# A decoder layer's first chunk: value and logit sums taken in four steps, as pairs of modulation panels arrive

## The chip, the cores and the metric

The kernel runs on the eight cores of one Trainium2 chip. Each core works on one sample of a batch of eight, with its own copy of every weight, and the cores exchange nothing. The time is the device time of the slowest core, in microseconds (us). A core has TensorE (matmuls and transposes, results in the eight banks of PSUM), VectorE, ScalarE, GpSimd and SyncE. Each runs its own program strictly in order and meets the others through semaphores. Transfers are issued from two places here: GpSimd issues the weights (they are cast from float32 to bfloat16 on the way), SyncE issues the activations. In the rows of the profile PE is TensorE's matmuls, PEld its weight loads, DVE is VectorE, ACT is ScalarE, POOL is GpSimd and SP is SyncE.

## What is computed

One sample is 2048 tokens of 1024 channels. The part that matters here is the head of the layer:

```
mod = silu(c) @ w_ada + b_ada                 # 6 vectors of 1024: sh1, sc1, g1, sh2, sc2, g2
h   = rmsnorm(x, norm1_g) * (1 + sc1) + sh1   # (2048, 1024)
proj = h @ w_in                               # q | k | v | forget logits | x_in | B | C
```

After that come forgetting attention over eight heads, a short gated convolution, an output projection, and a convolutional feed-forward block. The vectors sh1 and sc1 are needed before any projection can begin: each is 1024 long, and its 1024 by 1024 share of `w_ada` has to be loaded and multiplied first.

## The kernel before

The tokens are handled in tiles of 128 (16 tiles) and chunks of 512 (4 chunks). `build_sequence` writes one list, `SEQ`, of units of work with planned times. Every engine walks the same list and executes the units that concern it, so the planned times set the order on each engine, and semaphores set when things really happen. Chunk 0 is special, because at its start the weights are still on their way.

The units of the start are these.

- `me i` (TensorE, line 578): panel i of `w_ada`, 128 by 8 by 256, times silu(c); it gives two columns of modulation for each of 128 partitions. `mm i` (VectorE, line 834) adds the bias. The panels come in the order 4, 5, 6, 7 (the scale sc1), 0, 1, 2, 3 (the shift sh1), then the rest of the modulation much later. After the fourth panel line 838 makes A1 = (1 + sc1) * norm1_g. In the same units VectorE copies the constant rows that attention needs into KPAD and QPAD (lines 822 and 823).
- `ns t` (ScalarE, lines 707 to 712): sum of squares of tile t and its inverse root. `xn t` (VectorE, line 851): the normalised tile in bfloat16. `nb t` (TensorE, line 589): its eight transposes into one PSUM bank. `ev t` (VectorE, line 876) or `ea t` (ScalarE, line 720): the bank is read back in eight pieces, and each is scaled by A1 and shifted by sh1 into HT, the transposed input of all projections. For tiles 0 to 3 these wait for all eight panels.
- `v t`, `fg`, `qk n`, `cx/cc/cb j` (TensorE, line 565): projections of eight matmuls each over the eight 128-channel columns of HT: values of tile t, forget logits, keys (n = 4 to 7) and queries (n = 0 to 3), and the three parts of the gated convolution for channel group j.
- `vc` copies values out of PSUM (VectorE, 881). `fe` is the exponential and logarithm of the forget logits (ScalarE, 729 and 731), `f1`, `f2`, `f3` their running sum in parts (VectorE, 889 to 912).
- For each key or query group: `sq` squares it (ScalarE, 742), `fin` sums over the head (TensorE, 600), `rl` is the logarithm and exponential (ScalarE, 750 and 752), and `kd` (VectorE, 943) or `qm` (VectorE, 931) multiplies.
- The convolution of group j: `xs` (ScalarE, 759), `cz` (VectorE, 954 to 957), `ct` (VectorE, 965 to 971), `bs` (ScalarE, 766), `cm` (GpSimd, 1106). XS and AV are single buffers, so group j+1 waits for `cm j`.

GpSimd issues the eight panels, then w_v, w_k, the four panels of w_c, and w_q, all in its first ten microseconds (lines 1062 to 1070). SyncE issues two small tables, tiles 0 and 1 of x into the two X buffers (line 1176), and later each tile t + 2 once tile t has been read (line 1185). Tile 4 also waits until w_v has landed (line 1184).

TensorE's order in chunk 0 is `v0` to `v3`, `nb4`, `fg`, `qk4`, `qk5`, `fin4`, `qk6`, `fin5`, `nb5`, `qk7`, and so on; `projection_units` and `tensor_order` write it. A planner (`_take`) hands out PSUM banks, and `FREED` holds the wait before a bank is used again. `n_ev` counts the pieces of HT that must be in place.

Of the kernel before, what the change touches and what calls it, by code (L numbers as in the profile page):

```python
# [32 lines left out]
    "v_set", "v_oh", "v_gqk", "v_me", "v_a1", "v_xn", "v_ev", "v_v", "v_f", "v_qc", "v_k", "v_q", "v_z", "v_conv", "v_md", "v_a2",  # L33
# [97 lines left out]
def tensor_order():  # L131

    order = []
    for tc in range(4):
        extra = {}
        if tc == 0:
            extra[0] = [("na", 4)]
        if tc < 3:
            for k, n in enumerate((3, 7, 10, 14) if tc == 0 else (1, 4, 7, 10)):
                t = 4 * (tc + 1) + k  # L140
                if tc:
                    extra[n] = [("na", t)]
# [12 lines left out]
        order += merge(proj, attention_units(tc - 1), 1.1) if tc else proj  # L155
# [36 lines left out]
def build_sequence():  # L192
# [92 lines left out]
def n_ev(t):  # L285


    return 8 * (t // 2 + 1) if t < 4 else 16 + 8 * (t - 3) if t < 8 else 48 + 8 * (t // 4 - 1)
# [54 lines left out]
for _u in SEQ:  # L343
# [52 lines left out]
def build_nc():  # L396
# [12 lines left out]
    with (  # L409
# [101 lines left out]
        PANELS = [4, 5, 6, 7, 0, 1, 2, 3] + list(range(8, 24))  # L511
# [5 lines left out]
        def tile_of(t):  # L517

            return X[t % 2] if t < 16 else X5[t % 4]

        def tensor_program(pe):
# [4 lines left out]
            def projection(u, part):  # L526
# [41 lines left out]
            for u in SEQ:  # L568
# [12 lines left out]
                elif u[0] == "nb":  # L581
# [8 lines left out]
                    ins.then_inc(s["pe_tr"], 1)  # L590
                elif u[0] == "h":
# [96 lines left out]
        def scalar_program(act):  # L688
# [3 lines left out]
            for u in SEQ:  # L692
                if u[0] == "ns":
                    t = u[1]
                    if t < 16:
                        act.wait_ge(s["d_x%d" % (t % 2)], 16 * (t // 2 + 1))
# [16 lines left out]
                elif u[0] == "ea":  # L713
                    t = u[1]
                    act.wait_ge(s["pe_tr"], t + 1)
                    act.wait_ge(s["v_me"], 8)
                    act.wait_ge(s["v_a1"], 1)
                    P = bank(BANK["nb", t]).bitcast(BF16)
                    for c in range(8):
                        act.activation(out=HT[0][:, c, t * 128:(t + 1) * 128], in_=P[:, c * 128:(c + 1) * 128], func=AF.Identity,  # L720
                                       scale=A1[:, c:c + 1], bias=MODFM[:, c:c + 1]).then_inc(s["a_ev"], 1)
# [87 lines left out]
        def vector_program(dve):  # L809
# [15 lines left out]

            for u in SEQ:
                if u[0] == "mm":
                    i = u[1]
                    pn = PANELS[i]
                    if i == 0:  # L830
                        dve.memset(VONES, 1.0).then_inc(s["v_oh"], 1)
                    constant_rows(i)
# [34 lines left out]
                elif u[0] == "ev":  # L867
# [189 lines left out]
        def gpsimd_program(pool):  # L1057
# [111 lines left out]
        def sync_program(sp):  # L1169
# [163 lines left out]
```

## Time and profile before

| what | us |
|---|---|
| median of three runs | 968.37 |
| lowest and highest | 966.52, 969.49 |
| profiled execution, device time | 968.96 |
| its span on the slowest core (core 1) | 967.2 |
| spans of the eight cores | 962.2 to 967.2 |

The profile page gives TensorE as busy for 866.4 us of the span (90%), VectorE for 543.8, ScalarE for 464.6 and GpSimd for 181.1. The span runs from the first to the last instruction of the core; the device time is 1.8 us more. All positions below are microseconds from the start of the span. The head of the kernel, before the dense part begins, is the stretch from 0 to about 100 us.

### The profile page before, as it was taken

Reading aid. Unit: us, or ns where it says so; the run is one execution under the profiler, and the core shown is the slowest. Engines: PE = TensorE matmul, PEld = TensorE weight load, DVE = VectorE, ACT = ScalarE, POOL = GpSimd, SP = SyncE. Lnnn points to the kernel's source line nnn. Section 1 sums busy time; section 2 is a strip of 40 time slices with the busy share of each in tenths; the row PEclk is TensorE's granted clock in tenths of the full one; section 3 lists DMA queues with packets and bytes.
Section 4 is the critical chain, followed back from the end, with each engine's and each line's share of the span. In section 5 each row is a group of like instructions: output and inputs, shape, how many; then the busy total and the mean of one; then the engine's idle time right before and its main releaser. Section 6 shows DMA issues by size and latency. Waiting matters only on the chain.

```text
span 967.2 us, 14697 instructions; the slowest of 8 cores (962.2 to 967.2 us)
## 1 busy us (share of the span) xinstructions
PE 866.4 (90%) x4448; PEld 401.0 (41%) x4448; DVE 543.8 (56%) x742; ACT 464.6 (48%) x686; POOL 181.1 (19%) x218
## 2 busy tenths in 40 slices
PE   1289869787989897999999999999999999999998
PEld 1234424343434343444444444444444444444443
DVE  4547645653474344324256788884356778778322
ACT  2334566576677776888723445454113434434000
POOL 3001032013102621000002332330001332331000
PEclk9989989999999999999999999999999999999999
DMA  8998375372301211955547877761686444331232
GB/s 163 185 201 171 55 125 92 47 137 43 52 23 55 67 45 43 209 161 148 159 121 188 161 131 118 122 114 36 189 217 148 70 69 85 66 65 23 91 126 88
DMA packets 54651, 106.63 MB, mean 110 GB/s; under 512 B 28592, under 2 KB 29872, under 8 KB 54192
## 3 DMA queue, kind: packets, MB, share of 16 engines
q0 software_dynamic: 13968, 47.73, 30.5%
q1 hardware_dynamic: 40608, 57.96, 21.1%
q8 instruction: 39, 0.64, 0.3%
q14 instruction: 36, 0.29, 0.1%
HBM read 129.29 MB, written 16.78 MB: 151 GB/s over the span
## 4 chain that ended last, share of the span: by engine, by line
PE 66%; DVE 11%; issue 9%; DMA 6%; ACT 6%; POOL 1%; DVEq 0%; ACTq 0%; POOLq 0%; SPq 0%
PE ps L666 23%; PE ps L565 16%; PE ps L683 16%; PE ps L632 5%; PE ps L649 4%; DMA arena<-w_v 4%; DVE arena L1021 3%; DMA arena<-x 2%; DVE arena L1024 2%; ACT arena L774 2%; DVE arena L919 1%; ACT arena L707 1%; DVE arena L931 1%; DVE arena L876 1%; ACT arena L750 1%
## 5 line engine op out<-in xcount | busy, mean ns | idle before, releaser
L666 PE MATMUL ps<-arena 128*128 128x512 bf16 x1408 | 307.3, 380 | 4.9 <-DVE arena L865 2.8
L565 PE MATMUL ps<-arena 128*128 128x512 bf16 x1056 | 273.6, 395 | 28.1 <-DVE arena L919 16.1
L666 PEld LDWEIGHTS ps<-arena 128*128 128x128 bf16 x1408 | 137.7, 98 | 172.9 <-issue 9.2
L565 PEld LDWEIGHTS ps<-arena 128*128 128x128 bf16 x1056 | 101.9, 101 | 154.1 <-issue 55.9
L774 ACT ACTIVATE arena<-ps 128x1024 bf16<-128x1024 f32 (+2 forms) x160 | 140.1, 895 | 51.0 <-PE ps L636 28.1
L683 PE MATMUL ps<-arena 128*128 128x512 bf16 x704 | 152.3, 379 | 0.9 <-DVE arena L1024 0.9
L1021 DVE SCALAR_TENSOR_TENSOR arena<-ps,arena 128x1023 f32<-128x1023 f32 x88 | 112.6, 1279 | 64.9 <-POOL arena L1134 32.5
L1024 DVE SCALAR_TENSOR_TENSOR arena<-ps,arena 128x1022 f32<-128x1022 f32 x88 | 112.8, 1282 | 9.2
L803 ACT ACTIVATE arena<-ps,arena 128x1024 f32<-128x1024 f32 x88 | 96.1, 1108 | 41.8 <-PE ps L666 41.6
L683 PEld LDWEIGHTS ps<-arena 128*128 128x128 bf16 x704 | 68.8, 98 | 84.1 <-issue 1.3
L632 PE MATMUL ps<-arena 128*128 128x512 bf16 (+1 forms) x320 | 90.5, 354 | 9.3 <-ACT arena L774 8.3
L649 PE MATMUL ps<-arena 128*128 128x512 bf16 (+1 forms) x320 | 85.4, 351 | 0.0
L807 ACT ACTIVATE arena<-arena 128x1024 f32<-128x1024 f32 x44 | 46.5, 1058 | 75.2 <-DVE arena L1024 74.6
L707 ACT ACTIVATE arena<-arena 128x1024 bf16<-128x1024 f32 x32 | 33.7, 1054 | 69.5 <-DMA arena<-x1d 35.0
L1062 POOL DMA_DIRECT2D arena<-w_up x44 | 25.0, 568 | 212.8 <-PE ps L666 190.8
L851 DVE TENSOR_SCALAR arena<-arena 128x1024 bf16<-128x1024 f32 x32 | 24.1, 752 | 66.9 <-ACT arena L712 49.9
L1159 POOL TENSOR_TENSOR arena<-arena 128x1024 bf16<-128x1024 f32 x20 | 47.0, 2351 | 77.5 <-DVE arena L1024 77.5
L802 ACT ACTIVATE arena<-ps 128x2 f32<-128x2 f32 x44 | 7.6, 173 | 96.1 <-PE ps L666 96.1
L1051 DVE TENSOR_TENSOR arena<-ps,arena 128x512 f32<-128x512 f32 x32 | 22.0, 688 | 53.7 <-PE ps L683 53.6
L632 PEld LDWEIGHTS ps<-arena 128*128 128x128 bf16 x320 | 30.3, 99 | 43.9 <-issue 19.5
L1011 DVE TENSOR_TENSOR arena<-ps,arena 128x512 f32<-128x512 f32 x32 | 21.5, 686 | 43.8 <-PE ps L565 40.1
L649 PEld LDWEIGHTS ps<-arena 128*128 128x128 bf16 x320 | 30.4, 99 | 33.5 <-issue 2.4
(89 smaller groups left out, 634.6 us busy)
## 6 DMA issues: line engine op xcount, KB each, us to landing
arena<-w_up POOLq DMA_DIRECT2D x44, 512.0 KB, 6.4
arena<-x SPq DMA_DIRECT2D x32, 512.0 KB, 5.3
arena<-w_ada POOLq DMA_DIRECT2D x24, 512.0 KB, 8.7
arena<-x1d SPq DMA_DIRECT2D x24, 512.0 KB, 5.4
x1d<-arena SPq DMA_DIRECT2D x16, 512.0 KB, 3.2
out<-arena SPq DMA_DIRECT2D x16, 512.0 KB, 3.2
arena<-w_down POOLq DMA_DIRECT2D x22, 256.0 KB, 8.0
arena<-w_out SPq DMA_DIRECT2D x8, 512.0 KB, 3.9
```

The costliest lines, as they stand in the source:

```text
L565: ins = pe.matmul(bank(BANK[u]), lhs, rhs, start=kc == 0, stop=kc == 7)
L632: ins = pe.matmul(P[:, off:off + n], KPAD[:, h, kb * 128:(kb + 1) * 128], QPAD[:, h, q0:512], start=True, stop=kind == "f")
L649: ins = pe.matmul(A[:, q0:512], VT[kb][:, h // 2, c0:c0 + 128], PT[i % 3][:, off:off + n], start=kb == 4 * tc, stop=i in GROUP_END and kb ...
L666: ins = pe.matmul(P[:, t2 * 512:(t2 + 1) * 512], UPAN[idx % 3][:, kc, gv * 128:(gv + 1) * 128], H2T[:, kc, hf * 1024 + t2 * 512:hf * 1024 ...
L683: ins = pe.matmul(bank(BANK["y", hf, g]), GT[j][:, t8 * 128:(t8 + 1) * 128], WDN[:, j, nh * 512:(nh + 1) * 512], start=j == 0, stop=j == N ...
L707: act.activation(out=SQJ, in_=tile_of(t), func=AF.Square, accum_out=SSQ[:, t:t + 1]).then_inc(s["a_ssq"], 1)
L774: act.activation(out=PT[i % 3][:, 0:width], in_=bank(BANK["s", i], 2)[:, 0:width], func=AF.Exp).then_inc(s["a_p"], 1)
L803: act.activation(out=AC[n % 4], in_=P, func=AF.Copy, scale=pk["fcw"][:, 3 * cc + 2:3 * cc + 3]).then_inc(s["a_sc"], 1)
L807: act.activation(out=AC[(2 * idx) % 4], in_=AC[(2 * idx) % 4], func=AF.Silu).then_inc(s["a_silu"], 1)
L1021: dve.scalar_tensor_tensor(out=ac[:, 1:1024], in0=P[:, 0:1023], scalar=pk["fcw"][:, 3 * cc + 1:3 * cc + 2], in1=ac[:, 1:1024], op0=ALU.mul ...
L1024: dve.scalar_tensor_tensor(out=ac[:, 2:1024], in0=P[:, 0:1022], scalar=pk["fcw"][:, 3 * cc:3 * cc + 1], in1=ac[:, 2:1024], op0=ALU.mult, o ...
L1159: pool.tensor_tensor(out=GT[j], in0=AC[(2 * idx) % 4], in1=AC[(2 * idx + 1) % 4], op=ALU.mult).then_inc(s["p_gt"], 1)
```

## The change

The panels of sc1 and sh1 now alternate (4, 0, 5, 1, 6, 2, 7, 3), so that after each two panels the scale and the shift of two of the eight channel columns are known. HT of chunk 0 is filled unmodulated: one copy per tile (`cp`), all four tiles. Then, pair by pair, one column is modulated in place by VectorE and one by ScalarE (`mo`), 512 tokens at once, and TensorE adds the two columns' share to the values of the four tiles and to the forget logits (`v0`, `f0`): five groups of two matmuls for each pair, in five PSUM banks that stay open. Tiles 2 and 3 of x get buffers of their own and are issued at the start. w_v is issued after the second panel instead of after the eighth. Tile 4 of x now waits for the last panel. The constant rows are units of their own (`cr`). In the order of chunk 0 the transposes of tiles 4 to 7 stand after `qk5`, `cb0`, `cb2` and `qk1`; they stood after `v3`, `qk6`, `cb1` and `qk1`.

```diff
-    main = [group(("v", 4 * tc + t4)) for t4 in range(4)] + [group(("fg", tc))]
+    main = [group(("v", 4 * tc + t4)) for t4 in range(4)] + [group(("fg", tc))] if tc else [[]] * 5
...
-            for k, n in enumerate((3, 7, 10, 14) if tc == 0 else (1, 4, 7, 10)):
+            for k, n in enumerate((6, 9, 11, 14) if tc == 0 else (1, 4, 7, 10)):
...
+    lands = (11.5, 16.0, 28.0, 32.0, 36.0, 40.0, 43.5, 47.0)
     for i in range(8):
-        put(9.0 + 4.1 * i, ("me", i), ("mm", i))
+        put(lands[i] + 0.2, ("me", i), ("mm", i))
+    for i in range(4):
+        put((33.0, 33.4, 41.0, 47.8)[i], ("mo", i))
+        for t in range(4):
+            put((34.0, 36.5, 44.0, 49.5)[i], ("v0", t, i))
+        put((34.0, 36.5, 44.0, 49.5)[i], ("f0", i))
...
-        put(40.0 + t // 2, ("ea" if t % 2 else "ev", t))
-    now = 45.0
+        put((17.0, 20.5, 28.0, 32.5)[t], ("cp", t))
+        put(51.5, ("vc", t))
+    for h in range(8):
+        put((7.0, 7.0, 18.0, 21.0, 21.0, 38.0, 42.0, 42.0)[h], ("cr", h))
+    now = 51.5
+    put(now, ("fe", 0))
+    put(now + 1.8, ("f1", 0))
+    put(now + 4.5, ("f2", 0))
+    put(now + 7.0, ("f3", 0))
...
-        PANELS = [4, 5, 6, 7, 0, 1, 2, 3] + list(range(8, 24))
+        PANELS = [4, 0, 5, 1, 6, 2, 7, 3] + list(range(8, 24))
...
+                elif u[0] in ("v0", "f0"):
+                    i = u[-1]
...
+                    pe.wait_ge(s["v_ev"], i + 1)
+                    pe.wait_ge(s["a_ev"], i + 1)
+                    for kc in (2 * i, 2 * i + 1):
...
+                        ins = pe.matmul(bank(BANK[key]), lhs, rhs, start=kc == 0, stop=kc == 7)
...
+                elif u[0] == "cp":
+                    t = u[1]
+                    dve.wait_ge(s["pe_tr"], t + 1)
+                    dve.tensor_copy(out=HT[0][:, :, t * 128:(t + 1) * 128],
+                                    in_=bank(BANK["nb", t]).bitcast(BF16).rearrange("p (a b) -> p a b", b=128)).then_inc(s["v_cp"], 1)
+                elif u[0] == "mo":
+                    c = 2 * u[1]
+                    dve.wait_ge(s["v_cp"], 4)
+                    dve.wait_ge(s["v_me"], c + 2)
+                    dve.wait_ge(s["v_a1"], u[1] + 1)
+                    dve.tensor_scalar(out=HT[0][:, c, :], in0=HT[0][:, c, :], scalar1=A1[:, c:c + 1], scalar2=MODFM[:, c:c + 1],
+                                      op0=ALU.mult, op1=ALU.add).then_inc(s["v_ev"], 1)
...
             for i in range(8):
+                if i == 2:
+                    pool.dma_start(out=WV, in_=Dm["w_v"]).then_inc(s["d_wv"], 16)
                 pool.dma_start(out=WADA[i], in_=Dm["w_ada"][PANELS[i]]).then_inc(s["d_ada%d" % i], 16)
-            pool.dma_start(out=WV, in_=Dm["w_v"]).then_inc(s["d_wv"], 16)
...
-            for t in range(2):
-                sp.dma_start(out=X[t], in_=Dm["x"][rows(t), :]).then_inc(s["d_x%d" % t], 16)
+            for t in range(4):
+                sp.dma_start(out=tile_of(t), in_=Dm["x"][rows(t), :]).then_inc(s["d_x2" if t == 2 else "d_x3" if t == 3 else "d_x%d" % t], 16)
...
                     if t == 2:
-                        sp.wait_ge(s["d_wv"], 16)
+                        sp.wait_ge(s["d_ada7"], 16)
                     sp.dma_start(out=X[t % 2], in_=Dm["x"][rows(t + 2), :]).then_inc(s["d_x%d" % (t % 2)], 16)
```

The scalar program has the same `mo` for the odd column (an Identity activation with A1 as scale and the shift as bias).

## Rows read from the trace of the kernel before

**Rows 1.** The page: share of the chain that ended last, by line.
```profile
PE ps L666 23%; PE ps L565 16%; PE ps L683 16%; PE ps L632 5%; PE ps L649 4%; DMA arena<-w_v 4%; DVE arena L1021 3%; DMA arena<-x 2%; DVE arena L1024 2%; ACT arena L774 2%; DVE arena L919 1%; ACT arena L707 1%; DVE arena L931 1%; DVE arena L876 1%; ACT arena L750 1%
```

**Rows 2.** The chain of waits, 0 to 112: start, length, what.
```profile
5.90 39.92 DMA arena<-w_v
...
46.36 17.78 DMA arena<-x
```

**Rows 3.** Waits of SyncE's queue, 0 to 80: total, times, longest.
```profile
SPq L1184 <- DMA arena<-w_v: 16.5, 1, 16.5
```

**Rows 4.** Windows: length, busy us (instructions) by engine, granted clock, DMA share, GB/s.
```profile
41.00:46.00 5.00, 0.21 (x8) 0.13 (x5) 4.31 (x18) 3.98 (x12) 0.04 (x1) 1.00 1.01 162
46.00:51.70 5.70, 5.53 (x14) 1.98 (x15) 0.87 (x2) 1.74 (x5) 2.01 (x3) 1.00 1.03 175
51.70:56.00 4.30, 4.27 (x20) 1.77 (x18) 0.00 (x0) 0.00 (x0) 0.00 (x0) 1.00 0.99 203
56.00:60.70 4.70, 0.03 (x1) 0.06 (x2) 1.03 (x2) 1.65 (x4) 0.00 (x0) 0.77 1.04 208
60.70:65.30 4.60, 4.60 (x17) 2.15 (x18) 3.54 (x11) 1.01 (x2) 0.00 (x0) 0.50 1.00 182
```

**Rows 5.** Timeline, TensorE: start, length, line, count, idle before and its releaser.
```profile
40.65 0.57 PE L578 MATMUL ps<-arena 128*128 128x1 bf16 x16 [3.89 <-DMA arena<-w_ada]
...
46.17 9.80 PE L565 MATMUL ps<-arena 128*128 128x512 bf16 x32 [4.96 <-DVE arena L876]
...
60.67 1.01 PE L589 MATMUL ps<-arena 128*128 128x128 bf16 x8 [4.71 <-DVE arena L851]
...
99.98 0.38 PE L600 MATMUL ps<-arena 128*128 128x512 bf16 x1 [1.45 <-ACT arena L742]
```

**Rows 6.** Timeline, ScalarE.
```profile
57.66 1.06 ACT L707 ACTIVATE arena<-arena 128x1024 bf16<-128x1024 f32 x1 [9.93 <-DMA arena<-x]
...
64.28 1.06 ACT L707 ACTIVATE arena<-arena 128x1024 bf16<-128x1024 f32 x1 [4.79 <-DMA arena<-x]
...
66.05 0.69 ACT L729 ACTIVATE arena<-ps,arena 128x512 f32<-128x512 f32 x1
...
67.46 0.58 ACT L742 ACTIVATE arena<-ps 128x512 bf16<-128x512 f32 x1
...
74.41 0.60 ACT L742 ACTIVATE arena<-ps 128x512 bf16<-128x512 f32 x1
74.91 0.68 ACT L750 ACTIVATE arena<-ps,arena 128x512 f32<-128x512 f32 x1
...
76.22 0.58 ACT L759 ACTIVATE arena<-ps 128x512 f32<-128x512 f32 x1
```

**Rows 7.** Timeline, VectorE.
```profile
77.20 2.85 DVE L943 TENSOR_TENSOR arena<-ps,arena 64x512 bf16<-64x512 f32 x4
80.08 0.69 DVE L954 TENSOR_TENSOR arena<-ps,arena 128x512 f32<-128x512 f32 x1
...
85.71 0.69 DVE L954 TENSOR_TENSOR arena<-ps,arena 128x512 f32<-128x512 f32 x1 [2.29 <-ACT arena L759]
...
89.05 2.10 DVE L876 TENSOR_SCALAR arena<-ps,arena 128x128 bf16<-128x128 bf16 x8
...
97.80 0.69 DVE L954 TENSOR_TENSOR arena<-ps,arena 128x512 f32<-128x512 f32 x1 [2.29 <-ACT arena L759]
```

**Rows 8.** Groups by line and shape, VectorE, 0 to 300: count, busy, mean ns.
```profile
L865 DVE TENSOR_SCALAR arena<-arena 128x512 bf16<-128x512 bf16 x16 | 5.4, 411 | 0.0
```

**Rows 9.** Lines 1067 and 1070, the issues of w_k and w_q.
```profile
L1067 POOL DMA_DIRECT2D arena<-w_k x1: 604/604/604, 6.4 to 6.4; - x1
...
DMA to landing us min/median/max: 46.4/46.4/46.4
...
L1070 POOL DMA_DIRECT2D arena<-w_q x1: 547/547/547, 9.8 to 9.8; - x1
...
DMA to landing us min/median/max: 74.7/74.7/74.7
```

More of the change, by code:

```diff
@@ L285, in n_ev @@
 def n_ev(t):
[L288 removed]
+    return 4 + 8 * (t - 3) if t < 8 else 36 + 8 * (t // 4 - 1)
 def product_done(idx):
@@ L357 @@
     if _u[0] == "me":
-        _take(_u, _one(4, 5, 6, 7), [("v_me", _k)])
+        _take(_u, _one(2, 3), [("v_me", _k)])
     elif _u[0] == "nb":
         if _u[1] < 4:
-            _take(_u, _one(0, 1, 2, 3), [("a_ev", 4 * (_u[1] + 1))] if _u[1] % 2 else [("v_ev", n_ev(_u[1]))])
+            _take(_u, _one(0, 1), [("v_cp", _k)])
         else:
             _take(_u, _one(6, 7) if _phase == 3 else _misc, [("v_ev", n_ev(_u[1]))])
+    elif _u[0] == "v0" and _u[2] == 0:
+        _take(("v", _u[1]), _one(4, 5, 6, 7), [("v_v", _u[1] + 1)])
+    elif _u == ("f0", 0):
+        _take(("fg", 0), _one(0, 1), [("a_e", 1)])
     elif _u[0] == "v":
-        _take(_u, _misc, [("v_v", _k)])
+        _take(_u, _misc, [("v_v", _k + 4)])
     elif _u[0] == "fg":
-        _take(_u, _misc, [("a_e", _k)])
+        _take(_u, _misc, [("a_e", _k + 1)])
     elif _u[0] == "qk":
@@ L590, in tensor_program @@
                     ins.then_inc(s["pe_tr"], 1)
+                elif u[0] in ("v0", "f0"):
+                    i = u[-1]
+                    key = ("v", u[1]) if u[0] == "v0" else ("fg", 0)
+                    if i == 0:
+                        freed(key)
+                    if u == ("v0", 0, 0):
+                        pe.wait_ge(s["d_wv"], 16)
+                    if u == ("f0", 0):
+                        pe.wait_ge(s["p_wfg"], 1)
+                    pe.wait_ge(s["v_ev"], i + 1)
+                    pe.wait_ge(s["a_ev"], i + 1)
+                    for kc in (2 * i, 2 * i + 1):
+                        if u[0] == "v0":
+                            lhs, rhs = HT[0][:, kc, u[1] * 128:(u[1] + 1) * 128], WV[:, kc, 0:512]
+                        else:
+                            lhs, rhs = WFG[:, kc, :], HT[0][:, kc, :]
+                        ins = pe.matmul(bank(BANK[key]), lhs, rhs, start=kc == 0, stop=kc == 7)
+                    if i == 3:
+                        ins.then_inc(s["pe_v" if u[0] == "v0" else "pe_fg"], 1)
                 elif u[0] == "h":
@@ L695, in scalar_program @@
                     if t < 16:
-                        act.wait_ge(s["d_x%d" % (t % 2)], 16 * (t // 2 + 1))
+                        if t in (2, 3):
+                            act.wait_ge(s["d_x%d" % t], 16)
+                        else:
+                            act.wait_ge(s["d_x%d" % (t % 2)], 16 * (t // 2 + (0 if t >= 4 else 1)))
                     elif t < 24:
@@ L712, in scalar_program @@
                     act.activation(out=RSTD[:, t:t + 1], in_=RSTD[:, t:t + 1], func=AF.Exp, scale=-0.5).then_inc(s["a_rstd"], 1)
[L713 to L721, printed above, removed]
+                elif u[0] == "mo":
+                    c = 2 * u[1] + 1
+                    act.wait_ge(s["v_cp"], 4)
+                    act.wait_ge(s["v_me"], 2 * u[1] + 2)
+                    act.wait_ge(s["v_a1"], u[1] + 1)
+                    act.activation(out=HT[0][:, c, :], in_=HT[0][:, c, :], func=AF.Identity, scale=A1[:, c:c + 1],
+                                   bias=MODFM[:, c:c + 1]).then_inc(s["a_ev"], 1)
                 elif u[0] == "fe":
@@ L1174, in sync_program @@
             sp.dma_start(out=KB, in_=Dm["kb"]).then_inc(s["d_kb"], 16)
-            for t in range(2):
-                sp.dma_start(out=X[t], in_=Dm["x"][rows(t), :]).then_inc(s["d_x%d" % t], 16)
+            for t in range(4):
+                sp.dma_start(out=tile_of(t), in_=Dm["x"][rows(t), :]).then_inc(s["d_x2" if t == 2 else "d_x3" if t == 3 else "d_x%d" % t], 16)
             for u in SEQ:
-                if u[0] == "xn" and u[1] + 2 < NT:
+                if u[0] == "xn" and 2 <= u[1] and u[1] + 2 < NT:
                     t = u[1]
```

36 lines of the change are left out of this document (14 added, 22 removed), and 2 rows, old and new, of the table SEMS.

## The prediction

> **What bounds the kernel now.** I read the page's chain by line first: most of it is TensorE at dense work, but 4% is one transfer, w_v, and 2% transfers of x [rows 1]. The chain in order of time shows where they lie: w_v until 45.82 us, then x until 64.14 [rows 2]. So the first 64 us are a queue of transfers. The waits of SyncE's queue tie the two together: the load of tile 4 of x stood 16.5 us behind w_v [rows 3], though its buffer was free. The windows show the transfer engines full throughout (share 0.99 to 1.04 [rows 4]). TensorE's timeline shows what this costs: 32 matmuls from 46.17, nothing after them, then tile 4's transposes at 60.67, after 4.71 us idle for VectorE's `xn4` [rows 5], which waited for ScalarE and tile 4, read from 57.66 [rows 6]. ScalarE's and VectorE's timelines show who is last from there: ScalarE works in one string from tile 5 (64.28) to `xs0` (76.22) [rows 6], VectorE ends its last `kd` at 80.05 and starts the first `cz` at 80.08, and later `cz` follow at the pace of the single-buffered convolution [rows 7]. `fin0` at 99.98 still waits 1.45 us for ScalarE [rows 5]. Behind it everything is released by other work, nothing by a fixed arrival.
>
> **Transfers.** Ahead of the release of tile 4 the bytes are the same: tables, four tiles of x, eight panels, w_v. With the engines full [rows 4] the last of them lands when the last did, at 45.8 [rows 2]; it is now a panel and not w_v. Bounds: the last panel's 40.65 before [rows 5] and w_k's 6.4 + 46.4 = 52.8 [rows 9]. I take 45.8. Tile 4 is then released at the same time, beside the same w_k and w_c, and is read at 57.66, tile 5 at 64.28, as before. The four tiles issued at once only delay panels 0 and 1 and w_v, for which nothing on the path waits: pair 0 needs tile 3 transposed anyway.
>
> **The first sums.** Before, TensorE starts at 46.17 with 32 + 8 matmuls to do. Now, after 45.8: the panel's matmuls 0.57 [rows 5], bias about 0.2, `mo` 0.41 on VectorE [rows 8] and on ScalarE about 0.69 (`fe` has the same 128x512 [rows 6]), and hand-overs, so pair 3 starts at about 47.6. Ten matmuls remain. Matmuls ran at 4.27/20 = 0.214 us in the third window and at 5.53/14 = 0.395 in the second [rows 4], though its granted clock reads 1.00; in the fifth it reads 0.50, the 1.2 GHz level, so I allow twice 0.214 = 0.427: 4.3 us, ready at 51.9 at the latest. w_k lands at 52.8, so the values and logits are hidden under a transfer. `qk4` and `qk5` follow, 16 matmuls, 3.4 to 6.8 us, until 56.2 to 59.6.
>
> **Then TensorE waits again.** `fin4` needs `sq4`, which stands behind `ns4` on ScalarE; `ns4` takes 66.05 - 64.28 = 1.77 [rows 6], so until 59.4, and `sq` 0.5 (74.91 - 74.41). `nb4` needs `xn4`, as before at 60.67. The cover is 0.4 us for `fin4` and about 1 us more before ScalarE's string feels it. So `fg`, `qk4`, `qk5` (24 matmuls, 5.1 us) that stood behind `nb4` now stand before it.
>
> **What sets the end from 64.28.** ScalarE: `ns5` 1.77 to 66.05; then no `fe` (67.46 - 66.05 = 1.41 gone), `sq4`, `sq5`, `rl4` already done, and `ns6` moved behind `bs0`. Left are `sq6`, `rl5`, `sq7`, `rl6`, `xs0`, `rl7`; `rl` takes 76.22 - 74.91 = 1.31 [rows 6], `xs` 0.5. Sum 66.05 + 2 x 0.5 + 3 x 1.31 + 0.5 = 71.5. TensorE is ahead of it: `nb4` to 61.5, `qk6` at the low level to 64.9, `qk7` to 67.0, `cx0` to 69. VectorE then does `kd7`, half of 2.85 [rows 7], and starts `cz0` at about 73.2 against 80.08: 6.9 us earlier. Its backlog (`ev4` 2.1, `f2`, `kd4`, `xn5`, `f3`) ends by 68.3, when `kd5` becomes possible, so it hides there. `vc` and `f1` run before 57 in an idle VectorE (third window: 0 busy [rows 4]).
>
> **The convolution.** Unburdened, a group takes 85.71 - 80.08 = 5.63; the next two, with one `ev` of 2.10 and one `xn` among them, took (97.80 - 85.71)/2 = 6.05 each [rows 7]. Now `ev5`, `xn6` stand here too, beside `ev6`, `xn7`: two burdened groups of three become at most three. 3 x 6.05 = 18.15 against 17.72, at least 0.4 lost; I take 0.6. Bounds: 0 (both fit into the idle 2.29 before a `cz` [rows 7]) and 2.10 + 0.75, if none does. `fin0` comes 6.9 - 0.6 = 6.3 earlier, at 93.7.
>
> **Covers.** w_c and w_q: w_k lands at 52.8, w_q at 84.5 [rows 9], the four w_c between, evenly spaced at 59, 65, 72 and 78; needed now at 67, 73, 78, 84, and w_q at 89. Tiles 6 and 7 are issued when tiles 4 and 5 are normalised, as before. Nothing behind has a fixed time, so all of it moves. 968.96 - 6.3 = 962.7 for the profiled execution. The median lies 0.6 below it: 968.37 - 6.3 = **962.1**.
>
> **Rivals.**
>
> *The release slides.* Each us by which the last panel lands after 45.8 moves tiles 4 and 5, and so all, by 1 us. For: four tiles of x now share the first 20 us and the last small share of a transfer may lag. Against: the queue is full either way. With 1.5 to 5 us late: 963.6 to 967.1. With w_k's 52.8 it would be 969.1.
>
> *The pairs bring nothing ahead*, because TensorE meets their waits in order too late and does all 40 matmuls after 47.6: 5.7 us for 14, 5.6 for 26, 3.4 for `qk4`, `qk5`: `nb4` at about 62.6, 2 us late. 964.1. Against: each pair's panels land several us before the next pair's.
>
> *VectorE takes it back.* Every `ev` and `xn` in the convolution adds its whole length, 2 x (2.10 + 0.75) = 5.7: 6.9 - 5.7 = 1.2, 967.2, no change.
>
> *TensorE stays slow (the one that ends slower).* Its work from 47.6 to 60.7 is in pieces with gaps, and gaps cost it its clock: after 4.7 us idle the record reads 0.50 for 4.6 us [rows 4]. If it stays there until `qk1`, the 16 projections from `qk6` to `qk1` take 16 x 8 x 0.427 = 54.6 us from 61.5, plus 2: `fin0` at 118, 18 us later than before, 986. It decides once some 44 of these 128 matmuls are slow: 8 are counted already, TensorE would be through `qk1` at about 92.4, 1.3 ahead of ScalarE, and (6.3 + 1.3)/0.214 = 36 more use up lead and gain. Against: from 61.5 no long gap is left, and twice before it rose within 6 us of steady work [rows 4].
>
> On this the Trainium skill ("TensorE: Matmul & The Clock Gate", "A second HAM failure mode: psum-queue depth-cycling") says that a kernel whose groups go from bank to bank with short idles between can swing between the levels and pay again each time. By that rule the last rival would be the outcome; the rows so far bear it out only after real idles.
>
> **Chances.** Forecast 0.55, own range 960.5 to 964; still earlier release or less burden 0.08 (958.5 to 960.5); slide 0.17; no lead 0.05; VectorE takes it back 0.08; slow TensorE or a slide past w_k 0.07. The range 959 to 967 leaves out two in ten. What a measurement can tell is 0.3%, 2.9 us, so faster means below 965.5: 0.55 + 0.08 + 0.05 and half of the slide, 0.77. Same 0.17, slower 0.06.
>
> **What would show it.** Release: tile 4's load is issued at 46, `ns4` at 57.7, `ns5` at 64.3; later by d moves all by d. Sums: pair 3 at 47.6, `qk4` at 52.8 released by w_k, a gap ahead of `nb4` at 60.7. String: `cz0` at 73.2, `cz3` at 91.5, `fin0` at 93.7. Behind it: waits as before, every position 6.3 earlier. It is wrong if tile 4 lands elsewhere, if `cz0` is released by TensorE, or if the lead at `fin0` shrinks before chunk 1 ends.

## The result, and the profile after

The changed kernel takes 961.54 us (median of 4 runs, 960.85 to 961.86), the kernel before 968.87 (4 runs, 966.52 to 969.49): 0.9928 of it, 95% interval 0.9912 to 0.9945, so 7.3 us faster. The prediction was 962.1. The profiled execution took 961.86; its spans are 954.2 to 960.1 us. The page, of its slowest core (core 3):

```profile
PE ps L698 23%; PE ps L577 19%; PE ps L715 16%; PE ps L664 5%; PE ps L681 4%; DMA arena<-w_ada 4%; DVE arena L1064 3%; DMA arena<-x 2%; DVE arena L1067 2%; ACT arena L808 2%; ACT arena L742 1%; DVE arena L962 1%; PE ps L668 1%; ACT arena L820 1%; DVE arena L911 0%
```

Where w_v had 4% of the chain [rows 1], a panel of w_ada has 4%, and x still 2%: another transfer stands in the same place. The chain of waits of the same core shows it in order of time (start, length, what):

```profile
5.90 39.61 DMA arena<-w_ada
...
46.06 18.11 DMA arena<-x
...
64.31 1.16 ACT arena L742 x2
...
66.14 0.61 ACT arena L776
...
66.98 0.38 PE ps L632
67.36 2.69 PE ps L577 x8
```

The panel ends at 45.51 where w_v ended at 45.82, and x at 64.17 where it ended at 64.14 [rows 2] (those rows are of core 1, which was the slowest before). The release of tile 4 did not move; what stands behind it is shorter. TensorE's timeline on core 3 (start, length, line, count, idle before and its releaser) answers [rows 5]:

```profile
38.72 4.42 PE L620 MATMUL ps<-arena 128*128 128x512 bf16 x10 [2.22 <-DVE arena L884]
...
43.41 2.74 PE L620 MATMUL ps<-arena 128*128 128x512 bf16 x10
...
47.90 2.32 PE L620 MATMUL ps<-arena 128*128 128x512 bf16 x10 [0.98 <-ACT arena L754]
50.05 0.54 PE L590 MATMUL ps<-arena 128*128 128x1 bf16 x16
52.45 2.32 PE L620 MATMUL ps<-arena 128*128 128x512 bf16 x10 [1.85 <-ACT arena L754]
54.60 3.62 PE L577 MATMUL ps<-arena 128*128 128x512 bf16 x16
59.83 0.38 PE L632 MATMUL ps<-arena 128*128 128x512 bf16 x1 [1.61 <-ACT arena L776]
60.27 0.61 PE L601 MATMUL ps<-arena 128*128 128x128 bf16 x8
...
66.98 0.38 PE L632 MATMUL ps<-arena 128*128 128x512 bf16 x1 [2.43 <-ACT arena L776]
67.31 2.75 PE L577 MATMUL ps<-arena 128*128 128x512 bf16 x8
...
94.27 0.38 PE L632 MATMUL ps<-arena 128*128 128x512 bf16 x1
```

The reader is to see the four pairs (38.72 to 52.45), `qk4` and `qk5` at 54.60, done by 58.2, and then 1.61 us of idle ahead of `fin4`: TensorE still waits for tile 4, with `nb4` at 60.27 where it was at 60.67 or, on this core, 60.26 before. `fin0` is at 94.27; it was at 99.67 on this core.

The prediction's numbers were for core 1, so here are ScalarE's and VectorE's timelines of core 1 in the changed kernel, against [rows 6] and [rows 7]:

```profile
56.42 1.06 ACT L742 ACTIVATE arena<-arena 128x1024 bf16<-128x1024 f32 x1 [1.94 <-DMA arena<-x]
...
62.98 1.06 ACT L742 ACTIVATE arena<-arena 128x1024 bf16<-128x1024 f32 x1 [2.11 <-DMA arena<-x]
...
64.81 0.60 ACT L776 ACTIVATE arena<-ps 128x512 bf16<-128x512 f32 x1
...
68.39 0.58 ACT L793 ACTIVATE arena<-ps 128x512 f32<-128x512 f32 x1
```

```profile
71.82 0.69 DVE L997 TENSOR_TENSOR arena<-ps,arena 128x512 f32<-128x512 f32 x1
...
77.76 0.68 DVE L997 TENSOR_TENSOR arena<-ps,arena 128x512 f32<-128x512 f32 x1
...
83.45 0.69 DVE L997 TENSOR_TENSOR arena<-ps,arena 128x512 f32<-128x512 f32 x1 [2.29 <-ACT arena L793]
...
89.48 0.68 DVE L997 TENSOR_TENSOR arena<-ps,arena 128x512 f32<-128x512 f32 x1
```

From tile 5 (62.98) to `xs0` (68.39) ScalarE takes 5.4 us and not 11.9; `cz0` follows at 71.82 where it was at 80.08. What stood in that string before can be read beside [rows 6], from ScalarE of core 1 in the kernel before:

```profile
68.86 0.60 ACT L742 ACTIVATE arena<-ps 128x512 bf16<-128x512 f32 x1 [0.81 <-PE ps L565]
69.35 0.68 ACT L750 ACTIVATE arena<-ps,arena 128x512 f32<-128x512 f32 x1
...
70.80 0.60 ACT L742 ACTIVATE arena<-ps 128x512 bf16<-128x512 f32 x1
...
72.60 1.04 ACT L707 ACTIVATE arena<-arena 128x1024 bf16<-128x1024 f32 x1
```

Four pieces have left it: `fe` (66.05 to 67.46, 1.41 us), `sq4` and `sq5` with a wait of 0.81 for `qk5` between them (to 69.35, 1.89), `rl4` (to 70.80, 1.45) and the statistics of tile 6 (72.60 to 74.41, 1.81). They add up to 6.56 us. The first three left because TensorE did its work earlier; the fourth left because tile 6's place was moved.

Since one core is a small sample, this table holds the means over the eight cores of each profiled execution. "Tile 4" and "tile 5" are the starts of their statistics on ScalarE, "up" is the first matmul of the feed-forward block. Some executions run at a lower granted clock on some of the cores, whatever the kernel, so the times of e2, e4 and e9 leave out one execution each (1084 to 1100 us), and the kernel before, most of whose executions beside the experiments took 978 to 982 us in this way, is not used as their neighbour.

| kernel | us | tile 4 | tile 5 | nb4 | cz0 | cz3 - cz0 | fin0 | up |
|---|---|---|---|---|---|---|---|---|
| before | 968.87 | 57.37 | 63.89 | 60.38 | 79.82 | 17.73 | 99.72 | 483.10 |
| changed | 961.54 | 57.17 | 63.59 | 60.18 | 72.64 | 17.66 | 92.57 | 475.05 |
| changed, again (e5) | 961.98 | 56.79 | 62.94 | 59.80 | 71.86 | 17.65 | 91.69 | 473.91 |
| e1 order alone | 963.57 | 57.28 | 63.34 | 61.52 | 74.08 | 17.65 | 93.90 | 477.30 |
| e2 old order | 967.96 | 57.23 | 63.31 | 60.23 | 78.65 | 17.35 | 98.18 | 481.75 |
| e3 sums last | 962.56 | 57.95 | 62.97 | 60.95 | 72.33 | 17.66 | 92.16 | 475.15 |
| e4 tile 5 later | 963.29 | 57.23 | 66.52 | 60.24 | 73.51 | 17.67 | 93.36 | 476.20 |
| e6 release early | 958.64 | 55.17 | 60.15 | 58.62 | 69.94 | 17.66 | 89.78 | 471.29 |
| e7 the same, sums last | 961.54 | 58.95 | 63.29 | 61.95 | 73.27 | 17.66 | 93.10 | 474.85 |
| e8 pair 3 early | 961.87 | 56.88 | 63.34 | 59.89 | 72.23 | 17.66 | 92.07 | 474.34 |
| e9 release and pair 3 early | 957.37 | 53.69 | 59.98 | 58.13 | 69.45 | 17.65 | 89.28 | 472.70 |
| e10 release still earlier | 958.70 | 55.30 | 60.80 | 59.04 | 70.36 | 17.66 | 90.20 | 471.80 |
| e11 before, two edits | 960.37 | 52.24 | 61.96 | 60.11 | 71.44 | 17.66 | 91.27 | 473.56 |

Between the first two rows `fin0` comes 7.15 us earlier, `cz0` 7.18, tile 5 0.30. So 6.9 us lie between tile 5 and `cz0`, and 7.15 of the 7.3 measured are there by `fin0`. From `fin0` to "up" the cores need 382.5 in the mean (380.3 to 385.4) after 383.4 (381.5 to 385.7) before: what remains is within that spread.

e0 to e7 ran on one chip (number 7) and e8 to e11 on another (number 2). The changed kernel itself was repeated on chip 7 only (e5), so on chip 2 the nearest neighbour is e8, which differs from it by two moves and took 961.87. Differences between the two groups are between chips as well.

### The profile page after: what moved, and what is told of

It reads as the page before. It is cut to its first block, busy times and chain, and to the rows that moved or that the text cites. A ratio compares the mean times of both kernels' runs of the same rounds, so it can differ in the third digit from the quotient of the medians.

```text
span 960.1 us, 14730 instructions; the slowest of 8 cores (954.2 to 960.1 us)
## 1 busy us (share of the span) xinstructions
PE 863.3 (90%) x4448; PEld 400.2 (42%) x4448; DVE 545.3 (57%) x737; ACT 462.4 (48%) x674; POOL 182.4 (19%) x218
## 4 chain that ended last, share of the span: by engine, by line
PE 70%; DVE 8%; issue 8%; DMA 6%; ACT 5%; POOL 1%; ACTq 0%; DVEq 0%; SPq 0%; POOLq 0%
PE ps L698 23%; PE ps L577 19%; PE ps L715 16%; PE ps L664 5%; PE ps L681 4%; DMA arena<-w_ada 4%; DVE arena L1064 3%; DMA arena<-x 2%; DVE arena L1067 2%; ACT arena L808 2%; ACT arena L742 1%; DVE arena L962 1%; PE ps L668 1%; ACT arena L820 1%; DVE arena L911 0%
## 5 line engine op out<-in xcount | busy, mean ns | idle before, releaser
L698 PE MATMUL ps<-arena 128*128 128x512 bf16 x1408 | 307.3, 380 | 5.2 <-DVE arena L911 2.8
L577 PE MATMUL ps<-arena 128*128 128x512 bf16 x1016 | 260.4, 390 | 23.7 <-DVE arena L962 16.3
L698 PEld LDWEIGHTS ps<-arena 128*128 128x128 bf16 x1408 | 137.8, 98 | 173.2 <-issue 9.7
L577 PEld LDWEIGHTS ps<-arena 128*128 128x128 bf16 x1016 | 96.7, 100 | 141.9 <-issue 45.5
L715 PE MATMUL ps<-arena 128*128 128x512 bf16 x704 | 152.3, 379 | 0.8 <-DVE arena L1067 0.8
L715 PEld LDWEIGHTS ps<-arena 128*128 128x128 bf16 x704 | 68.8, 98 | 84.2 <-issue 1.3
L664 PEld LDWEIGHTS ps<-arena 128*128 128x128 bf16 x320 | 30.4, 99 | 43.1 <-issue 18.6
L1054 DVE TENSOR_TENSOR arena<-ps,arena 128x512 f32<-128x512 f32 x32 | 21.6, 686 | 43.5 <-PE ps L577 41.0
L681 PEld LDWEIGHTS ps<-arena 128*128 128x128 bf16 x320 | 30.4, 99 | 33.1 <-issue 1.8
```

The source lines that it names most:

```text
L577: ins = pe.matmul(bank(BANK[u]), lhs, rhs, start=kc == 0, stop=kc == 7)
L664: ins = pe.matmul(P[:, off:off + n], KPAD[:, h, kb * 128:(kb + 1) * 128], QPAD[:, h, q0:512], start=True, stop=kind == "f")
L681: ins = pe.matmul(A[:, q0:512], VT[kb][:, h // 2, c0:c0 + 128], PT[i % 3][:, off:off + n], start=kb == 4 * tc, stop=i in GROUP_END and kb ...
L698: ins = pe.matmul(P[:, t2 * 512:(t2 + 1) * 512], UPAN[idx % 3][:, kc, gv * 128:(gv + 1) * 128], H2T[:, kc, hf * 1024 + t2 * 512:hf * 1024 ...
L715: ins = pe.matmul(bank(BANK["y", hf, g]), GT[j][:, t8 * 128:(t8 + 1) * 128], WDN[:, j, nh * 512:(nh + 1) * 512], start=j == 0, stop=j == N ...
```

## The experiments

**e5, the changed kernel once more.**

> The changed kernel once more, unchanged, beside the runs of the kernel before on the same chip, so that the experiments have it as a neighbour. Every theory: 0.992 of the kernel before, 960.5 to 962.5, fin0 at 91.6 to 94.5 by core.

Measured 961.98 (960.97 to 962.17), `fin0` 90.8 to 93.2, on four cores a little earlier than expected. It is the neighbour for e1 to e7. In the mean of eight cores its `fin0` is 0.9 us earlier than in the first profile of the same kernel, so a difference of 1 us there says nothing. The kernel before, again:

> The kernel before once more, to see its head beside the others on the same chip. Every theory: fin0 at 99 to 100.5 by core.

Measured `fin0` at 99.1 to 100.3 on six cores, and at 102.9 and 103.4 on cores 0 and 1 (granted clock 0.955 over the span).

**e1, the order alone, in the kernel before.**

```diff
-            for k, n in enumerate((3, 7, 10, 14) if tc == 0 else (1, 4, 7, 10)):
+            for k, n in enumerate((6, 9, 11, 14) if tc == 0 else (1, 4, 7, 10)):
```

> The kernel before with one edit: tiles 4 to 7 are transposed at the places of the changed kernel (after qk5, cb0, cb2, qk1); panels, sums and transfers as before. Theory A (TensorE must wait for tile 4 anyway, what counts is how much work stands before that wait): the 40 first matmuls and qk4, qk5 run from 46.2 to about 61.5, fin4 and nb4 follow at about 61.6 to 62, one us after tile 4 is ready, then ScalarE's string from tile 5 (64.3) as in the changed kernel, less fe which still stands ahead of it. cz0 at about 74, 5 to 6 us faster than before, about 963.5. Theory B (the sums in pairs carry the gain): no more than 2 us faster, 967 or more.

Measured 963.57 (962.69 to 963.75). Theory A: 1.6 to 2 us short of the whole change, and `fin0` at 93.90, so 5.8 us of the 7.15 (of 8.0, if e5 is taken for the changed kernel). TensorE, slowest core (core 3):

```profile
45.02 14.71 PE L565 MATMUL ps<-arena 128*128 128x512 bf16 x56 [5.97 <-DVE arena L876]
60.75 0.38 PE L600 MATMUL ps<-arena 128*128 128x512 bf16 x1 [1.01 <-ACT arena L742]
```

All 56 matmuls (values, logits, `qk4`, `qk5`) run in one piece, and even so TensorE waits 1.01 us before `fin4`. What is still missing is shown by ScalarE of the same core:

```profile
67.69 0.69 ACT L750 ACTIVATE arena<-ps,arena 128x512 f32<-128x512 f32 x1 [0.63 <-DVE arena L943]
...
70.58 0.69 ACT L750 ACTIVATE arena<-ps,arena 128x512 f32<-128x512 f32 x1 [0.99 <-DVE arena L943]
```

`rl6` and `rl7` wait for VectorE's `kd`. VectorE has a backlog, because the value copies (`vc`, from 59.4) and the running sum (`f1`, from 61.2) stand behind `xn4` here, and in the changed kernel they are done before it. From tile 5 to `cz0` e1 needs 10.7 us in the mean and the changed kernel 9.05. `fe` itself is done by 60.0 here, ahead of tile 5, and is no part of that.

The edit moves the transposes of tiles 4, 5, 6 and 7 together. No run moves tile 4 alone, so how much of the 5.8 us is the work ahead of tile 4 and how much the 1.81 us of tile 6's statistics is not shown.

**e2, the old order in the changed kernel.**

```diff
-            for k, n in enumerate((6, 9, 11, 14) if tc == 0 else (1, 4, 7, 10)):
+            for k, n in enumerate((4, 7, 10, 14) if tc == 0 else (1, 4, 7, 10)):
```

The statistics of tile 4 follow `fe` directly, and `f1` goes ahead of `xn4`, so that the order can be met.

> The changed kernel with the transposes of tiles 4 to 7 back at the old places relative to the keys and the convolution: before qk4, after qk6, after cb1, after qk1. Sums in pairs, panels and transfers stay. Theory A: TensorE is done with the first sums at about 53 and then idles until tile 4 at about 60; qk4 and qk5 (3.4 us) and their squares come behind it, and ScalarE's string after tile 5 is longer by sq4, sq5, rl4: some 3.5 to 4.5 us slower than the changed kernel, 965 to 966. Theory B: within 1 us of the changed kernel, 961 to 962.5.

Measured 967.96 (967.45 to 969.60), 6.0 us slower than e5: the direction of A, but more than its 3.5 to 4.5. Nearly the whole gain is gone. TensorE, slowest core (core 6):

```profile
49.47 3.58 PE L620 MATMUL ps<-arena 128*128 128x512 bf16 x10 [1.85 <-ACT arena L754]
59.94 1.01 PE L601 MATMUL ps<-arena 128*128 128x128 bf16 x8 [6.88 <-DVE arena L897]
60.75 5.24 PE L577 MATMUL ps<-arena 128*128 128x512 bf16 x16
```

The sums are done at 53 and TensorE idles 6.88 us; then the 16 matmuls of `qk4` and `qk5` take 5.24 and not 3.62, at a granted clock of 0.69. The early sums are worth what TensorE finds to do with the time. What the expectation left out is tile 6, which is back ahead of `sq7`, and here has not yet landed (ScalarE, core 6):

```profile
71.15 1.06 ACT L742 ACTIVATE arena<-arena 128x1024 bf16<-128x1024 f32 x1 [1.23 <-DMA arena<-x]
```

That wait is 0.7 to 1.8 us long on all eight cores, and 1.8 us of statistics follow it.

**e3, all sums behind the last panel.**

```diff
-            put((34.0, 36.5, 44.0, 49.5)[i], ("v0", t, i))
-        put((34.0, 36.5, 44.0, 49.5)[i], ("f0", i))
+            put(49.5 + 0.1 * i, ("v0", t, i))
+        put(49.5 + 0.1 * i, ("f0", i))
```

> The changed kernel, but all four pairs' sums stand behind the last panel's matmuls on TensorE; columns are still modulated pair by pair. Theory A: 40 matmuls from about 48 (at the low clock at first, some 11 us) and qk4, qk5 end at about 62.5, fin4 and nb4 about 2 us later than in the changed kernel, and most of this is taken up before the convolution because tile 5 is read at 63 to 64.3 anyway: 0.5 to 2 us slower than the changed kernel, 962 to 963.5. Theory B: the whole lead of the first sums (about 6 us) is lost, 967 or more.

Measured 962.56 (961.00 to 962.98), `fin0` 92.16: 0.6 to 1 us slower by the median, with overlapping ranges, and no different at `fin0`. Theory B fell, and of A's 0.5 to 2 us it is the lower end that is left. TensorE, slowest core (core 7):

```profile
45.65 11.25 PE L620 MATMUL ps<-arena 128*128 128x512 bf16 x40
56.73 3.62 PE L577 MATMUL ps<-arena 128*128 128x512 bf16 x16
61.02 0.38 PE L632 MATMUL ps<-arena 128*128 128x512 bf16 x1 [0.67 <-ACT arena L776]
```

The sums overlap the modulation of the last pair and end at 56.7, and the idle before `fin4` shrinks to 0.67.

**e4, tile 5's statistics later.**

```diff
-                    extra[n] = [("nb", t)] + ([("na", t + 1)] if k < 3 else [])
+                    extra[n] = [("nb", t)] + ([("na", t + 1)] if k in (1, 2) else [])
+            if tc == 0:
+                extra[8] = [("na", 5)]
```

> The changed kernel with one edit: the statistics and normalisation of tile 5 stand after qk7 and fin6 in the planned order and not after nb4, so ScalarE squares qk6 and qk7 before it waits for tile 5. Theory C (from 64.3 on the string behind tile 5's landing sets the end, and TensorE's idle ahead of a fin costs it its clock on some cores): sq6, rl5, sq7 (2.3 us) leave the string, cz0 starts 1.5 to 2.5 us earlier, the idle of up to 2.4 us before the sums of qk6 and qk7 goes, fin0 at 89.5 to 91 on all cores, 959 to 960. Theory D (the single-buffered convolution or tile 6 is next and holds the end where it is): no change, 961 to 962.

Measured 963.29 (962.78 to 964.41): theory C fell, and D too, for it is 1.3 us slower than e5 by time and 1.7 by `fin0`. ScalarE, slowest core (core 1):

```profile
64.72 0.60 ACT L778 ACTIVATE arena<-ps 128x512 bf16<-128x512 f32 x1 [2.35 <-PE ps L579]
...
66.67 0.60 ACT L778 ACTIVATE arena<-ps 128x512 bf16<-128x512 f32 x1
67.16 1.05 ACT L744 ACTIVATE arena<-arena 128x1024 bf16<-128x1024 f32 x1
```

ScalarE now waits 2.35 us for TensorE, which does `qk6` slowly after its idle (3.02 us on this core, where the full clock gives 1.89). The string of ScalarE up to `xs0` has the same pieces as in the changed kernel, tile 5's statistics among them, and the same length: 5.6 us here, 5.4 on core 1 there. In the changed kernel it starts when tile 5 is read, at 63.6 in the mean (62.9 in e5); here it starts with `sq6` once `qk6` is done, at 64.0. So nothing left the string, and its start came later. Only core 4, whose TensorE kept its clock (`qk6` in 1.89 us), came out ahead of the same core in e5 (`fin0` 90.65 against 91.72).

**e6, tiles 4 and 5 released by the sixth panel.**

```diff
-                        sp.wait_ge(s["d_ada7"], 16)
+                        sp.wait_ge(s["d_ada5"], 16)
```

> The changed kernel, with tiles 4 and 5 of x released by the sixth modulation panel and not by the eighth (their buffers are free by then). Theory A (the landing of tiles 4 and 5 sets the head of the kernel): both land some 4 to 5 us earlier, by about 52 and 58, the last panel lands up to 5 us later, at about 49.5, its pair's sums end at about 54 to 55, qk5 at 58 to 59, and TensorE goes into fin4 and nb4 with little or no idle; nb4 at 59 to 60, qk6 at the full clock, no waiting for tile 5: cz0 2 to 4 us earlier than in the changed kernel, 957.5 to 960. Theory E (the transfers are one full queue, so what tile 4 gains the last panel loses one for one): no change or slower, 961 to 964.

Measured 958.64 (957.71 to 960.92), 3.3 us faster than e5; `fin0` in the mean came 1.9 us earlier than in e5, "up" 2.6. Theory A, except that the last panel landed only 1.0 us later than in e5 in the mean, and not up to 5. The chain of waits of its slowest core has its last long transfer before 21.6, one of x; then:

```profile
47.02 1.22 DVE arena L856
...
48.72 1.21 DVE arena L856
...
52.05 2.33 PE ps L620 x10
54.52 0.70 ACT arena L763
...
55.94 1.15 ACT arena L742 x2
```

Now the copies of constant rows (856), the last `mo`, pair 3 (620) and `fe` (763) set the time at which tile 4 (742) is dealt with. On none of the eight cores do the statistics of tile 4 or tile 5 wait for a transfer any more, where in the changed kernel both did on all eight. The arrival of these two tiles was the gate, and it was held back without need. The edit releases both, and which of the two counts for more is not separated.

**e7, the same with all sums last** (both diffs above).

> The previous kernel with all sums behind the last panel. Theory A (the pairs' lead is worth nothing while TensorE waits for tile 4, and is worth something once it does not): the 40 matmuls stand behind a panel that lands at about 49.5 and end at 60 to 62, qk5 at 64 to 65.5: nb4 4 to 6 us later than with the pairs, 961.5 to 965, so 3 to 5 us slower than the previous kernel. Theory F (the lead is worth nothing in any order, since low and full clock even it out): within 1 us of the previous kernel.

Measured 961.54 (959.61 to 962.17): 2.9 us slower than e6, at the lower edge of theory A; by `fin0` 3.3. F fell. Once tile 4 is not waited for, it pays to form the sums in pairs, against the same kernel with the sums last. Against the old way of forming them it pays less, as e11 will show.

**e8, pair 3 earlier.**

```diff
-        put((7.0, 7.0, 18.0, 21.0, 21.0, 38.0, 42.0, 42.0)[h], ("cr", h))
+        put((7.0, 7.0, 18.0, 21.0, 21.0, 38.0, 34.0, 34.0)[h], ("cr", h))
...
-    lands = (11.5, 16.0, 28.0, 32.0, 36.0, 40.0, 43.5, 47.0)
+    lands = (11.5, 16.0, 28.0, 32.0, 36.0, 40.0, 43.5, 43.6)
```

> The changed kernel with two places moved: the eighth panel's matmuls stand ahead of the third pair's sums, and the last two copies of constant rows stand in VectorE's idle stretch before 42 and not ahead of the last panels' bias. Pair 3 then starts 2 to 3.5 us earlier (48.5 to 50 and not 50.5 to 52.5). Theory A (tile 4's arrival is the gate and pair 3 has 1.6 to 2.7 us of cover before fin4): the idle before fin4 only grows, nothing else moves, within 1 us of the changed kernel, 961 to 962.5. Theory H (pair 3's lateness against the forecast is a loss): 2 to 3 us faster, 958.5 to 960.

Measured 961.87 (961.33 to 963.44): theory A. TensorE, slowest core (core 5):

```profile
46.13 4.48 PE L620 MATMUL ps<-arena 128*128 128x512 bf16 x20
52.41 3.61 PE L577 MATMUL ps<-arena 128*128 128x512 bf16 x16 [1.80 <-DMA arena<-w_k]
60.04 0.58 PE L632 MATMUL ps<-arena 128*128 128x512 bf16 x1 [4.01 <-ACT arena L776]
```

The sums end at 50.6; TensorE waits 1.80 us for w_k and then 4.01 for tile 4. On core 5 of the changed kernel `qk4` had followed the sums at 54.97. Nothing behind moved. On the other four cores (0, 1, 4 and 6) the sums ran more slowly (20 matmuls in 6.16 us on core 1) and `qk4` still followed them and not w_k.

**e9 and e10, early release with pair 3 earlier, and a release by the fifth panel** (e10: `d_ada4`).

> The same two moves in the kernel that releases tiles 4 and 5 by the sixth panel. Theory A (there the chain runs through the constant rows, the last bias, pair 3 and fe, no transfer): pair 3, and ScalarE's fe and statistics of tile 4 behind it, come 1.5 to 3 us earlier where the last panel has landed by 47; 1 to 2.5 us faster than that kernel, 956 to 957.5. Theory I (the last panel has not landed before pair 2 is done): within 0.7 us of it, 958 to 959.3.

> The previous kernel with the release by the fifth panel. Theory E (the queue is full; what tiles 4 and 5 gain beyond TensorE's need, the last panel loses): no better than the previous kernel, up to 2 us slower. Theory A, were arrival of tile 4 still the gate: 1 to 3 us faster than the previous kernel.

Measured 957.37 (956.94 to 959.53) and 958.70 (957.06 to 959.92). By time e9 is 1.3 us faster than e6, at the lower edge of theory A, but the ranges overlap and the chips differ. By `fin0` it is 0.5 earlier, within the 0.7 of theory I, and by "up" 1.4 later. So a gain of e9 over e6 is not shown, though tile 4's statistics came 1.5 us earlier. TensorE is then held by w_k on all eight cores (2.09 us of idle until 53.34 on the slowest core, 3.53 until 55.64 in e10), which neither theory had. For e10 theory E held as far as it was no faster.

The landings say what the earlier release cost (means of eight cores, against e8 on the same chip). In e9 tile 4 is issued 6.4 us earlier, at 38.6. The last panel lands 0.8 us later and w_k 2.5 us later. In e10 tile 4 is issued 9.6 us earlier, and the two land 2.3 and 3.4 us later. On chip 7 e6 against e5 shows the same as e9: issued 6.2 us earlier, and 1.0 and 2.2 us later.

**e11, two edits in the kernel before:** the order of e1, and

```diff
-                        sp.wait_ge(s["d_wv"], 16)
+                        sp.wait_ge(s["d_ada7"], 16)
```

> The kernel before with two edits: the order of the transposes of tiles 4 to 7 as in the changed kernel, and tile 4 of x released by the eighth panel (about 40.5) and not by w_v. No pairs, no panel order, no copies. Theory A: w_v lands up to 5 us later (about 50), its 40 sums end at about 61 and qk5 at 64.5 to 65, tile 4 and 5 are there, ScalarE's string starts by TensorE and not by tile 5: about as the kernel with early release and the sums last, 961 to 963.5. Theory J (the pairs are needed for any gain from the release): 965 or more.

Measured 960.37 (959.95 to 960.57), 0.6 below the range of theory A, and J fell. It is 1.5 us faster than e8 on the same chip, and 1.2 to 1.6 faster than the whole change on other chips. The expected delay of w_v did not come (it lands at 45.3 in the mean, as in the kernel before, at 45.4); w_k lands 0.8 us later. TensorE, slowest core (core 6):

```profile
46.12 13.97 PE L565 MATMUL ps<-arena 128*128 128x512 bf16 x54 [5.03 <-DVE arena L876]
59.92 0.38 PE L600 MATMUL ps<-arena 128*128 128x512 bf16 x1
```

The first sums start at 46.12, as in [rows 5], run without a gap into `qk5`, and `fin4` follows with no idle.

The fastest are e9 and e6, 957.4 and 958.6. e6 is 3.3 us better than the changed kernel on its chip, e9 4.5 better than e8 on its own, so both are better than both kernels. But e11, two edited lines in the kernel before, has most of that: e6 is 1.7 us ahead of it by the median, across chips and with overlapping ranges, and 1.5 by `fin0`. The two kernels also release tile 4 at different points. No run shows more than this for the pairs, the panel order, the copies and the new buffers of x.

## Why the prediction was right, and where a step missed

- **The release.** Said: the last transfer ahead of tile 4 lands at 45.8 as before, tile 4 is read at 57.66, tile 5 at 64.28. Core 3: 45.5, 57.27, 64.31. Core 1: 1.2 and 1.3 us earlier (56.42, 62.98). Mean of eight: 0.2 and 0.3 earlier. Right, and e6 shows that it was the gate.
- **Pair 3.** Said: starts at 47.6, ready at 51.9 at the latest, hidden under w_k, which releases `qk4` at 52.8. This step failed. It started at 50.51 on core 1 and 52.45 on core 3, and `qk4` followed it and not w_k. VectorE on core 3 shows why:

```profile
47.41 1.22 DVE L856 CAST arena<-arena 32x2048 bf16<-32x2048 f32 x1
...
49.12 1.22 DVE L856 CAST arena<-arena 32x2048 bf16<-32x2048 f32 x1
...
50.81 0.16 DVE L868 TENSOR_TENSOR arena<-ps,arena 128x2 f32<-128x2 f32 x1
...
51.52 0.41 DVE L884 TENSOR_SCALAR arena<-arena 128x512 bf16<-128x512 bf16 x1 [0.18 <-DVE arena L868]
```

  On VectorE two copies of constant rows stand in program order ahead of the last two panels' bias and end at 50.78. On TensorE pair 2's sums stand ahead of the last panel's matmuls, which so start at 50.05, 4.5 us after the panel has landed. The forecast counted from the panel's landing and forgot what is queued ahead. The miss cost nothing, for two reasons: ten matmuls took 2.32 us and `qk4`, `qk5` 3.62, the pace of the full clock and not the low one allowed for (10 matmuls took 3.29 on core 5); and the wait for tile 4 covered what was left (1.61 us on core 3, 2.71 on core 1). e8 takes the miss away and gains nothing, and on four of its cores shows the forecast's own picture, with w_k releasing `qk4` (at 52.4 on core 5).
- **24 matmuls before the wait.** Right in direction: e1 has 5.8 of 7.15 us by the order alone, e2 has 1.5 without it. But both edits move all four tiles, and e2's loss holds a wait for tile 6 of x. By the rows of the kernel before, 4.75 of the 6.56 us that left the string are `fe`, `sq4`, `sq5` and `rl4`, and 1.81 are tile 6's statistics, which the prediction had listed too.
- **The string behind tile 5.** Said: 73.2 - 64.28 = 8.9 us to `cz0`. Measured 8.84 on core 1 and 9.05 in the mean, where it was 15.9.
- **The convolution.** Said: 0.6 lost to `ev5` and `xn6`. Not lost: `cz0` to `cz3` takes 17.66 after 17.72 on core 1. Its groups took 5.94, 5.69 and 6.03: `ev5` and `xn6` fell into the first, `ev6` and `xn7` into the third, and the one between kept its idle of 2.29. The prediction read two burdened groups before; there was one. The groups took 5.63, 6.02 and 6.07, and only the second had an `ev` and an `xn`. So the additional `ev` and `xn` cost nothing in sum: the lower bound given was right, and the term was mis-sized by 0.6. Why the third group took 6.07 before, with neither in it, is left open.
- **The end.** `fin0` was said to come 6.3 earlier; it came 7.15 earlier in the mean. 0.6 of the difference is the convolution and 0.3 the release. On cores 3 and 5 it came only 5.4 and 5.0 earlier, and not as described: TensorE, and not ScalarE, is last there. Tile 5 came late there (64.3) and `qk6` was done early (1.89 us), so TensorE idled 2.43 us before a `fin`, and the next eight matmuls took 2.75 us on core 3 (granted clock 0.74 from 67 to 69.5) and 3.27 on core 5 (0.50). ScalarE's `xs0` then waited 0.33 and 0.91 us for TensorE, close to the sign by which the prediction said it would be wrong. On the others `qk6` was slow (3.16 on core 1, granted clock 0.57 from 60.2 to 63.2), tile 5 came at 63.0 to 63.9, and the idle was at most 0.64.
- **The rivals.** "The pairs bring nothing ahead" is half true: they do run ahead, but e3 shows that in this kernel their lead buys at most 1 us. The priced 2 us late did not come either: in e3 `nb4` is 0.8 to 1.2 us later. "The release slides" stayed within 1.3 us of its place. "VectorE takes it back" did not happen.
- **TensorE stays slow.** It did not: granted clock 0.97 from 70 to 94 on core 3, 1.00 on the others. What it did behind its idles on cores 3 and 1: after 3.62 us of work and 1.61 idle it was still at full pace; after 2.43 and 2.71 idle it was not. The length of the idle alone does not sort the cases: in e6 on core 5 the 16 matmuls of `qk4` and `qk5` took 5.30 us after 2.13 idle, in e9 on core 1 they took 3.61 after 2.55. The Trainium skill ("TensorE: Matmul & The Clock Gate", "A second HAM failure mode: psum-queue depth-cycling") tells of a kernel whose clock swings between its levels because TensorE idles briefly between groups of matmuls. The trace agrees with it only behind idles of 2 us and more.
- **Left open.** Why the time of the same program from `fin0` to the feed-forward block differs by 5 us from core to core was not tested. Nor is it settled whether e9 has anything over e6, or how the order's gain divides between tile 4 and tile 6.

## What to carry to other kernels

Ahead of a wait that a transfer sets, first ask how much work can stand in front of it; here the order of the transposes, which puts three groups of matmuls ahead of tile 4's and takes tile 6's statistics out of the string, was most of the gain, and rearranging how the earlier sums are formed was worth little until the wait itself was moved. Then ask why the transfer is released so late: a one-line release gave another 2 to 3 us. Try such one-line edits on the old kernel first: two of them (e11) gave at least as much as the whole change. And price an instruction by what is queued ahead of it on its engine, not by when its operand lands.

## What was not expected of the hardware

Two tiles of x issued 6.4 us earlier (e9 against e8), beside weights that already kept the transfer engines full (share 0.99 to 1.04 [rows 4]), delayed the panel that was nearly there by 0.8 us and w_k behind it by 2.5. The slower of the two tiles took 19.3 us to land and not 17.7, and so landed 4.8 us earlier. In e11 w_v did not land later (45.3), and w_k did by 0.8. The price of an early issue was paid mostly by the later transfer and not by the one about to land.

A slow TensorE was perhaps once of use. On six cores of the changed kernel `qk6` ran slowly (2.63 to 3.25 us), tile 5 was being read before it ended, and hardly any idle arose. On cores 3 and 5 `qk6` took 1.89 us and tile 5 was the latest of all, TensorE idled 2.4 us, was slow after it, and `fin0` was 1.4 to 2.6 us behind the other cores. The pace of `qk6` and the lateness of tile 5 go together in these cores, and no run parts them.
